# Gate groups between output tiles, and first FFN groups spread over the retention blocks, in a hybrid transformer layer

## The diff under test

`g_proj` takes a list of column blocks; the four groups of chunk 1 stand between output tiles 8 to 11 instead of ahead of them. The two FFN groups of the last chunk (ft 0 and 1), which stood ahead of the retention blocks, become four (ft 0 to 3) that stand behind the output tiles of blocks 1, 3, 4 and 6; ft 2 and 3 of this chunk get their own buffers (`aTe`), since their usual place is still in use by the retention, and are left out of the later FFN loop. One FFN group of chunk 0 stands ahead of the last transposes. The row `lnb1` lies 4 KB lower.

```diff
--- before.py
+++ after.py
@@ -1150,8 +1150,8 @@
         for j in range(4):
             rope_proj(wk, j, ck, kT[:, ck, j, :])
 
-    def g_proj(ck):
-        for j in range(4):
+    def g_proj(ck, js=range(4)):
+        for j in js:
             b = nb()
             fm_proj(wg, j, ck, b)
             act(gT[:, ck, j, :], PS(b), AF.Silu)
@@ -1340,6 +1340,13 @@
 
     aTo = [170, 173] + [116 + 3 * i for i in range(18)] + [202, 108]
     aT = [V(o * K, NT, BF16) for o in aTo]
+    aTe = {ft: V((98 + ft) * K, 512, BF16) for ft in (2, 3)}
+
+    def aT_cols(ft, t0, n):
+        if ft in aTe and t0 >= 1024:
+            return aTe[ft][:, t0 - 1024:t0 - 1024 + n]
+        return aT[ft][:, t0:t0 + n]
+
     sg = [V(90 * K + i * K, 512, BF16) for i in range(2)]
     nsg = [0]
 
@@ -1359,7 +1366,7 @@
         s_ = sg[nsg[0] % 2]
         nsg[0] += 1
         act(s_[:], PS(bg), AF.Silu)
-        tt(aT[ft][:, ck * 512:(ck + 1) * 512], s_[:], PS(bu), ALU.mult)
+        tt(aT_cols(ft, ck * 512, 512), s_[:], PS(bu), ALU.mult)
 
     gate_rows(0, 16, gate1)
     g_proj(2)
@@ -1370,28 +1377,31 @@
     ret_fwd(2, 0)
     ret_fwd(2, 1)
     g_proj(0)
-    g_proj(1)
     ret_bwd(0)
     ret_fwd(0, 0)
-    for t in range(8, 12):
+
+    for n_, t in enumerate(range(8, 12)):
         wout_tile(t)
+        g_proj(1, [n_])
     wf = {0: ffn_slot(0)}
     wm40, wm44 = None, None
     h2t_chunk(2)
-    for ft in (0, 1):
-        ffn_group(wf[0], ft, 2, [0, 2])
     wf[1] = ffn_slot(1)
+    between = {2: 0, 4: 1, 5: 2, 7: 3}
     for i in range(1, 8):
         ret_fwd(0, i)
         wout_tile(i - 1)
+        if i in between:
+            ffn_group(wf[between[i] // 2], between[i], 2, [0, 2])
         if i == 5:
             h2t_chunk(0)
     wout_tile(7)
+    ffn_group(wf[0], 0, 0, [0, 2, 4, 6])
     h2t_chunk(1)
-    for c in (0, 1):
-        for ft in (0, 1):
-            ffn_group(wf[0], ft, c, [0, 2, 4, 6])
-    lng1, lnb1 = V(82 * K, 1024, F32), V(100 * K, 1024, F32)
+    ffn_group(wf[0], 1, 0, [0, 2, 4, 6])
+    for ft in (0, 1):
+        ffn_group(wf[0], ft, 1, [0, 2, 4, 6])
+    lng1, lnb1 = V(82 * K, 1024, F32), V(96 * K, 1024, F32)
     dma(SP, lng1[:], bcast_row(R_LN1G, 1024), "lnpg")
     dma(SP, lnb1[:], bcast_row(R_LN1B, 1024), "lnpb")
     for t in [8, 9, 10, 11] + list(range(8)):
@@ -1404,7 +1414,7 @@
             wm40, wm44 = mod_load(40), mod_load(44)
             bset[0] = [0, 2, 4, 6]
         for ft in (sl * 2, sl * 2 + 1):
-            for ck in range(3):
+            for ck in range(3 if sl > 1 else 2):
                 ffn_group(wf[sl], ft, ck, [0, 2, 4, 6])
         if sl == 3:
             mod_slot(wm40, 40)
@@ -1436,7 +1446,7 @@
 
     def down(t, half, b, fts):
         for ft in fts:
-            mm(PS(b), aT[ft][:, t * 128:(t + 1) * 128], wd[ft][:, half * 512:(half + 1) * 512], ft == 0, ft == 21)
+            mm(PS(b), aT_cols(ft, t * 128, 128), wd[ft][:, half * 512:(half + 1) * 512], ft == 0, ft == 21)
 
     for n_, t in enumerate([8, 9, 10, 11] + list(range(8))):
         b0 = npair([0, 2, 4, 6])
```

## The program it belongs to

```python
h = x * (1 + sc1) + sh1
q, k, v, g, z, xbc, dt_raw = split(h @ w_in)
o_ret = silu(g) * rms_norm(bidir_scan(q, k, v, ...))      # 4 heads of 128
o_ssd = rms_norm(y * silu(z)) * ssd_norm_w                # y from a second scan
x  = layer_norm(ALPHA * x + g1 * (concat(o_ret, o_ssd) @ w_out))
h2 = x * (1 + sc2) + sh2
ffn = (silu(h2 @ w_gate) * (h2 @ w_up)) @ w_down          # D_FF = 2816 = 22 x 128
x  = layer_norm(ALPHA * x + g2 * ffn)
```

## Where the time went without the edit

| | |
|---|---|
| median of 2 runs | 757.25 us (756.45 to 758.05) |
| profiled execution's own time | 758.53 us |
| its span (slowest core, from the first to the last instruction) | 757.5 us |
| spans of the 8 cores | 747.4 to 757.5 us |
| PE (TensorE matmul) busy | 699.0 us, 92% |
| DVE (VectorE) / ACT (ScalarE) / POOL (GpSimd) busy | 48% / 44% / 34% |

### Profiler output for the unedited kernel

How to read it: one execution, slowest core, us unless ns; L and a number is a source line. 1 busy time by engine, 2 the same in 40 slices (tenths; PEclk the granted TensorE clock), 3 DMA queues, 4 the chain that set the end, 5 groups by cost and what they waited for, 6 DMA issues and landing times.

```text
span 757.5 us, 13080 instructions; the slowest of 8 cores (747.4 to 757.5 us)
## 1 busy us (share of the span) xinstructions
PE 699.0 (92%) x4406; PEld 368.8 (49%) x4406; DVE 364.2 (48%) x747; ACT 330.2 (44%) x626; POOL 257.8 (34%) x243
## 2 busy tenths in 40 slices
PE   0589999999999997997989999999999999999995
PEld 0456455654565553555554544444444444444442
DVE  1337216344689989477676312122112210078766
ACT  1238449569787456868586311111111110032211
POOL 4011230067565769867949930100000000000000
PEclk9989899899999999997989999999999999999999
DMA  7999932119383094983004972784443330322121
GB/s 151 147 255 137 170 69 31 27 39 151 55 122 57 2 173 119 270 161 116 1 29 53 173 108 29 86 109 56 55 57 56 53 58 3 79 89 112 56 83 57
DMA packets 62321, 69.21 MB, mean 91 GB/s; under 512 B 6160, under 2 KB 51888, under 8 KB 62256
## 3 DMA queue, kind: packets, MB, share of 16 engines
q0 software_dynamic: 46752, 38.36, 36.5%
q1 hardware_dynamic: 15504, 30.01, 12.7%
HBM read 98.32 MB, written 8.40 MB: 141 GB/s over the span
## 4 chain that ended last, share of the span: by engine, by line
PE 81%; DMA 7%; issue 4%; ACT 4%; DVE 3%; POOL 1%; ACTq 0%; DVEq 0%; SPq 0%; POOLq 0%
PE psum L440 78%; DMA arena<-w_in 4%; ACT arena L454 3%; PE psum L507 3%; DMA arena<-x 1%; DVE arena L474 1%; POOL arena L474 1%; ACT L454 1%; DVE arena L481 1%; DVE arena L486 1%; DMA arena<-sssd 1%; DMA ossd<-arena 0%; DVE arena L491 0%; POOL arena L501 0%; DVE psum L474 0%
## 5 line engine op out<-in xcount | busy, mean ns | idle before, releaser
L440 PE MATMUL psum<-arena 128*128 128x512 bf16 (+7 forms) x4200 | 668.1, 317 | 42.8 <-DMA arena<-w_ada 23.8
L440 PEld LDWEIGHTS psum<-arena 128*128 128x128 bf16 (+2 forms) x4200 | 338.6, 100 | 365.6 <-issue 68.6
L454 ACT ACTIVATE arena<-psum 128x512 bf16<-128x512 f32 (+2 forms) x228 | 128.8, 589 | 236.0 <-PE psum L440 222.6
L474 POOL TENSOR_TENSOR arena<-arena 128x512 bf16<-128x512 bf16 (+3 forms) x154 | 198.9, 1314 | 91.9 <-ACT arena L454 39.7
L454 ACT ACTIVATE arena<-arena 128x512 bf16<-128x512 f32 (+7 forms) x256 | 134.0, 547 | 139.7 <-DVE arena L486 68.0
L474 DVE TENSOR_TENSOR arena<-arena,psum 128x512 bf16<-128x512 bf16 (+3 forms) x115 | 83.8, 737 | 220.8 <-PE psum L440 198.5
L474 DVE TENSOR_TENSOR arena<-psum,arena 128x512 f32<-128x512 f32 (+3 forms) x116 | 71.9, 633 | 36.9 <-PE psum L440 32.4
L454 ACT ACT_TABLE_LOAD x34 | 43.6, 1283 | 26.7 <-PE psum L440 17.1
L474 DVE TENSOR_TENSOR psum<-psum,arena 128x512 f32<-128x512 f32 x56 | 37.3, 694 | 27.6 <-PE psum L440 22.1
L507 PE MATMUL psum<-arena 128*128 128x128 f32 (+2 forms) x206 | 38.4, 338 | 6.7 <-ACT arena L454 2.7
L454 ACT ACTIVATE arena<-psum,arena 128x512 bf16<-128x512 f32 (+1 forms) x48 | 33.5, 710 | 21.2 <-PE psum L440 17.9
(11 more groups left out here) (19 smaller groups left out, 67.7 us busy)
## 6 DMA issues: line engine op xcount, KB each, us to landing
arena<-w_ada POOLq DMA_DIRECT2D x12, 1024.0 KB, 18.6
arena<-x SPq DMA_DIRECT2D x6, 1024.0 KB, 15.0
arena<-w_in POOLq DMA_DIRECT2D x6, 1024.0 KB, 11.3
arena<-x SPq DMA_DIRECT2D x12, 512.0 KB, 6.4
arena<-w_gate POOLq DMA_DIRECT2D x11, 512.0 KB, 8.3
arena<-w_up POOLq DMA_DIRECT2D x11, 512.0 KB, 8.5
y<-arena SPq DMA_DIRECT2D x11, 512.0 KB, 2.6
arena<-w_down POOLq DMA_DIRECT2D x5, 1024.0 KB, 9.1
```

Of the source, the lines that this page charges most:

```text
L440: return P.op(PE, lambda e: e.matmul(out, lhsT=lhsT, rhs=rhs, start=start, stop=stop), [lhsT, rhs], [out], c)
L454: return P.op(ACT, lambda e: e.activation(out=out, in_=in_, func=func, **kw), [in_] + [v_ for v_ in (bias, scale) if isap(v_)], [out] + ([ ...
L474: return P.op(veng(eng), lambda e: e.tensor_tensor(out=out, in0=in0, in1=in1, op=op), [in0, in1], [out], vcost(eng, out, [in0, in1]))
```

## Timing with the edit

Slower: a run takes 0.83% more time than it did.

| | before | after |
|---|---|---|
| median | 758.02 us (10 runs) | 763.39 us (11 runs) |
| ratio, 95% interval | 1 | 1.0083 (1.0065 to 1.0101) |
| span of the profiled execution | 757.5 us | 761.6 us |
| median span of the cores of each die | 755.2 and 751.6 us | 758.4 and 758.5 us |
| PE matmuls, whole kernel | 4406 | 4406 |

A forecast was written before the change was run, and what follows sets the result against it. The prediction took TensorE to bound the kernel around the change, except at two seams waiting for layer norms. From 757.25 us, 7 us of gain and 2 us of table-load charge gave 752 us, 8 in 10 between 744 and 760.

The forecast's parts named there:

- Where the time could be won: Waits for layer norms behind output tiles 8 to 11 and tile 7 hold at most about 14.6 us, 1.9% of 757.25.
- The gain of 7 us: 2.5 us at the wait behind output tiles 8 to 11, 2.5 us behind tile 7, 2 us from TensorE's clock.
- the last of output tiles 8 to 11 was to end 1.7 us earlier: Ahead of the first seam: last output tile ends about one gate group (1.7 us) earlier; its layer norm still gates transposes.
- The charge of 2 us for table loads: ScalarE at the seams: Silu alternating with Ln/Exp can add six loads, 7.7 us, of which 2 us is charged.
- The rival named in the prediction: Silu awaits its table holding a bank pair; six loads plus 2 us on the path, about 767 us; over 2% slower 0.03.
- That output tiles queue behind the groups for the two bank pairs: Part of the 767 us case: output tiles queue while Silu, awaiting its table, holds one of only two bank pairs.

## Afterwards

### Why the prediction was wrong

The prediction summed 7 us of gain and 2 us of charge to 752 us; the kernel took 763.4, 0.83% slower than before by the ratio. The main cause is the alternation of Silu with the layer norms' Ln and Exp on ScalarE: its table loads, and the order that the program's scheduler makes because of them. With Copy in place of Silu in the moved groups, and the order made accordingly, the changed kernel took 0.9926 of the time before, against 1.0083 with Silu. Below, the mark is a small transpose that every kernel reaches ahead of all that moved, and times from it are medians over the eight cores.

- **Where the time could be won** was right: two seams, behind output tiles 8 to 11 and behind output tile 7, with 7.6 us of idle time and 7.0 us of missing clock. The FFN stage behind them stayed full (100 us busy of 100).
- **The gain of 7 us** was about right in size, but only without the tables. Compared at 32 loads each, the change is worth 5.2 us (0.9926 against 0.9994), by fuller seams and a clock that stays up. One step was too small: the last of output tiles 8 to 11 was to end 1.7 us earlier, and its sum came 5.8 us earlier, 45.8 us after the mark instead of 51.7.
- **The charge of 2 us for table loads** is the step that failed. The prediction counted six loads more; there were ten (34 to 44, seven of them in the stretch that it counted). It saw that ScalarE is busy for over 9 of 10 us at the seams and still took most of the price as hidden. The price was 0.9926 to 1.0083 on the changed kernel, of which the kernel before has 0.0006: 1.5%, about 11.4 us. (Gain and price are two parts of the same measured loss of 6.3 us, so that they add up to it is no check.)
- **A price that the prediction had no term for** is over half of that. The scheduler holds operations back to stay in one table, counts the switches, and orders everything else around them. With this order kept and only the loads taken away, the kernel took 1.0017: loads 5.0 us, order 6.9 us, each give or take 2. The loads are paid at the second seam, where one Silu between the layer norms brought two loads and put the last Ln/Exp pair off to 418.16. There the stretch between the two long runs of matmuls took 69.2 us with the loads and 65.9 without; on the profiled cores, 4.7 us apart there, 2.7 us of it is TensorE's granted clock, 0.83 in two windows and 1.00 without the loads. The order is paid at the first seam: the long run of matmuls starts 62.2 us after the mark when the order is made without tables, and 67.8 with them. ScalarE wrote the last two normalised tiles 12.8 us after their last sum instead of 6.7, 3.1 of it idle in front of an eviction that was next in its order.
- **The rival named in the prediction**, Silu waiting for its table on the path with nothing won, 767 us, had the engine and the alternation right. That its time is near is luck: 12 loads fewer in the same order gave back 5.0 us and not their 15.4, something was won, and the order's price was not in it. The range ended at 760, and the only loss that the prediction reckoned out was one at 767.
- **That output tiles queue behind the groups for the two bank pairs**, the other half of that rival, is not where the time went: without the tables the same groups stand between the same tiles and the kernel is faster than before, and with them the last sum over tiles 8 to 11 came 5.8 us earlier after the mark. That over tile 7 came 2.5 us later (120.8 against 118.3), with two more FFN groups (32 matmuls, 6.9 us) ahead of it.

The Trainium skill, "ScalarE: Activation LUTs", section "Rules for kernel authors", says to group functions by table set and to do all of one set before switching. By that rule the change would lose, and the runs agree: it broke up two blocks of Silu, and lost 0.83%. Section "What ACT_TABLE_LOAD costs" gives 1283 ns for a load, which is the mean in every trace here.

### What to carry to other kernels

Work that fills a gap on one engine brings its evictions along: before moving a matmul group between layer norms, look at which table its activation needs and count the switches, up to two for each group that stands alone. Where the engine that evicts is nearly full at the very wait that is to be filled, charge a part of them on the path (here 5.0 us of 12 loads of 1.28 us), with the clock that TensorE loses by the longer wait, and reckon that a scheduler that avoids switches may charge as much again in its order. Before comparing the starts of two stretches, look for a common mark ahead of the change: the cores of one execution were up to 10 us apart there. A cheap test is to issue a table-free function in the moved groups: if the change turns from loss to gain, the placement is good and the function is not.

### What the runs showed of the hardware beyond that

A VectorE product of two bf16 operands in SBUF (128x512) takes 0.41 us at its quickest and took 3.77 us beside GpSimd. Kernel after, timelines of POOL and of DVE:

```profile
339.76 4.26 POOL L474 TENSOR_TENSOR arena<-arena 128x512 bf16<-128x512 f32 x4
```

```profile
340.53 3.77 DVE L474 TENSOR_TENSOR arena<-arena 128x512 bf16<-128x512 bf16 x1
```

The four GpSimd operations take 1.03 to 1.17 us each and follow one another. The product, issued during the first, ends at 344.30, 0.3 us after the last (344.02): it came through only when the whole run had ended. That is not the rule. Six other products of this form in the same trace were issued while a GpSimd operation had some time to go, and each ended about 0.3 us after that one operation, five of them with the next one already running; they took 0.54 to 1.73 us. One of them, in the middle of a run of four:

```profile
332.64 4.49 POOL L474 TENSOR_TENSOR arena<-arena 128x512 bf16<-128x512 bf16 x4 [2.58 <-PE psum L440]
```

```profile
333.99 1.23 DVE L474 TENSOR_TENSOR arena<-arena 128x512 bf16<-128x512 bf16 x1
```

What set the long one apart, no run shows. The memset in its place, which reads nothing, took 0.48 us beside the same GpSimd work. The Trainium skill, "SBUF — State Buffer", section "Who interferes with whom", says that a VectorE instruction with two SBUF inputs contends with a GpSimd instruction that reads SBUF, over ports that only one of them holds at a time. The trace agrees in the six products that ended just behind the operation they met; the seventh waited longer than for one.
